# Mixer decay: the source token's sum as ScalarE's bias in four exponentials, one TensorE pass less

**Profile.** The page is one execution under the profiler, slowest core; times in us unless marked ns, Lnnn a source line. Parts: engine busy times, 40 slices in busy tenths (PEclk is TensorE's granted clock), DMA queues, the critical chain, the costliest instruction groups (busy, mean ns, idle before and its releaser), DMA issues.

```text
span 2810.8 us, 49025 instructions; the slowest of 8 cores (2778.0 to 2810.8 us)
## 1 busy us (share of the span) xinstructions
PE 2297.6 (82%) x14378; PEld 1219.8 (43%) x14378; DVE 1440.9 (51%) x2398; ACT 1290.2 (46%) x2394; POOL 808.2 (29%) x1469
## 2 busy tenths in 40 slices
PE   5789896975777799888998899868476459999998
PEld 3334443433444455444554455434254334444444
DVE  1122322124888888787788778853454512222312
ACT  2122322124777777676776677765432222222211
POOL 5211212023755455534444344532200000000100
PEclk9989998987988999989998999989777669999999
DMA  9965645377976455634334532355479671110201
GB/s 177 174 108 80 118 73 99 52 120 134 150 121 147 94 132 151 166 103 157 121 125 130 173 111 103 124 185 203 156 228 223 192 276 56 61 60 31 94 9 53
DMA packets 287375, 356.19 MB, mean 127 GB/s; under 512 B 125686, under 2 KB 221950, under 8 KB 280540
## 3 DMA queue, kind: packets, MB, share of 16 engines
q1 hardware_dynamic: 130460, 288.49, 31.1%
q0 software_dynamic: 156656, 64.56, 21.1%
HBM read 366.25 MB, written 98.04 MB: 165 GB/s over the span
## 4 chain that ended last, share of the span: by engine, by line
PE 46%; DVE 17%; DMA 11%; issue 11%; ACT 9%; POOL 3%; SPq 1%; DVEq 1%; ACTq 0%; another core or an unknown queue 0%; POOLq 0%
PE bank L455 9%; PE bank L458 9%; PE bank L483 6%; PE bank L503 5%; DVE arena L1433 4%; PE bank L674 2%; DVE arena L1480 2%; PE bank L646 2%; DMA arena<-wd 2%; DMA arena<-sss 2%; DVE arena L1696 1%; ACT arena L1119 1%; DMA arena<-xp 1%; DMA xms<-arena 1%; PE bank L656 1%
## 5 line engine op out<-in xcount | busy, mean ns | idle before, releaser
L1433 DVE SCALAR_TENSOR_TENSOR arena<-arena 128x512 f32<-128x512 f32 (+1 forms) x600 | 450.7, 751 | 91.5 <-ACT arena L1019 23.1
L503 PE MATMUL bank<-arena 128*128 128x512 bf16 (+1 forms) x1920 | 416.8, 367 | 71.9 <-POOL arena L1936 31.2
L1404 DVE TENSOR_TENSOR arena<-arena,bank 128x512 bf16<-128x512 f32 x176 | 120.8, 688 | 526.4 <-PE bank L458 492.1
L455 PE MATMUL bank<-arena 128*128 128x512 bf16 x1408 | 343.9, 388 | 35.0 <-DVE arena L1404 11.0
L483 PE MATMUL bank<-arena 128*128 128x512 bf16 (+1 forms) x1496 | 334.9, 382 | 21.0 <-DMA arena<-wd 21.0
L458 PE MATMUL bank<-arena 128*128 128x512 bf16 x1408 | 334.6, 381 | 0.0
L957 ACT ACTIVATE arena<-bank 128x512 f32<-128x512 f32 x176 | 104.5, 597 | 480.5 <-PE bank L455 480.5
L503 PEld LDWEIGHTS bank<-arena 128*128 128x128 bf16 x1920 | 167.5, 103 | 255.4 <-issue 122.7
L483 PEld LDWEIGHTS bank<-arena 128*128 128x128 bf16 (+1 forms) x1496 | 145.7, 99 | 195.4 <-issue 30.1
L455 PEld LDWEIGHTS bank<-arena 128*128 128x128 bf16 x1408 | 135.9, 99 | 199.0 <-issue 53.1
L458 PEld LDWEIGHTS bank<-arena 128*128 128x128 bf16 x1408 | 138.7, 99 | 169.4 <-issue 6.5
(11 more groups left out here) (246 smaller groups left out, 3942.7 us busy)
## 6 DMA issues: line engine op xcount, KB each, us to landing
arena<-uscr SPq DMA_DIRECT2D x160, 512.0 KB, 5.5
arena<-mscr SPq DMA_DIRECT2D x40, 1280.0 KB, 8.4
arena<-x SPq DMA_DIRECT2D x46, 512.0 KB, 4.3
x<-arena SPq DMA_DIRECT2D x32, 512.0 KB, 6.3
o_sss<-arena SPq DMA_DIRECT2D x16, 1024.0 KB, 6.9
arena<-xp SPq DMA_DIRECT2D x30, 512.0 KB, 5.0
uscr<-win POOLq DMA_DIRECT2D x48, 256.0 KB, 7.0
arena<-w2s SPq DMA_DIRECT2D x22, 512.0 KB, 12.3
```

The lines of the kernel that those rows point to most:

```text
L455: ins = pe.matmul(pg[:, :], F["WG"][j][:, k, o:o + 128], F["XNT"][:, k, :], start=k == 0, stop=k == 7)
L503: ins = pe.matmul(p[:, 0:t.T], slot[:, k * 256 + off:k * 256 + off + 128], X[:, k, 0:t.T], start=k == 0, stop=k == 7)
L1404: v.tensor_tensor(out=F["HT"][:, fc, :], in0=F["SG"][fc % 2], in1=BANK[2 * (fc % 2) + 1][:, :], op=ALU.mult).then_inc(*DVEd.up(("ht", ph, ...
L1433: v.scalar_tensor_tensor(out=xc[:, 0:T_], in0=wk[:, kk * sh:kk * sh + T_], scalar=PF[:, base + kk:base + kk + 1], in1=xc[:, 0:T_], op0=ALU ...
```

**Timings so far.**

| what | value |
|---|---|
| time, median of 3 runs | 2811.57 us (2808.58 to 2819.94) |
| the profiled execution's own time | 2811.85 us |
| its span on the slowest core (core 5) | 2810.8 us |
| TensorE matmul busy | 2297.6 us, 82% |
| VectorE busy | 1440.9 us, 51% |
| ScalarE busy | 1290.2 us, 46% |
| GpSimd busy | 808.2 us, 29% |
| share of the chain that ended last | TensorE 46%, VectorE 17%, DMA 11%, issue 11%, ScalarE 9%, GpSimd 3% |
| exponentials on line 1077 | 128, first at 679.0 us, last at 1832.6 us |

**Computes.**

```python
acs = jnp.cumsum(dt * A.reshape(G, R), axis=2)
seg = acs[:, :, :, None] - acs[:, :, None, :]
mask = jnp.tril(jnp.ones((q, q), bool))[:, :, None, None]
lmat = jnp.exp(jnp.where(mask, seg, -jnp.inf))
cb = jnp.einsum('bcign,bcjgn->bcijg', C, B)
w = cb[..., None] * lmat * dt[:, :, None]
y_diag = jnp.einsum('bcijgr,bcjgrp->bcigrp', w, x)
```

**Modification.** The matmul that brought the source token's negated sum into the exponents (line 553) is gone. Once for each tile ScalarE copies the column sums, times -1, from PSUM into a buffer `NACS`, and `lexp` becomes four activations of 128x128, one for each head, each with that head's column as the bias. The mask pass (line 552) and the four passes for the target token (line 555) stay.

```diff
+    NACS = [a.get([128, 4, 32]) for _ in range(2)]
...
             pe.matmul(p[:, :], IDB[:, :], bc(NEGB.unsqueeze(1), [128, 4, 128]), start=True, stop=False, skip_group_check=True)
-            pe.matmul(p[:, :], A3[0:96, s * 128:(s + 1) * 128], bc(INDB[0:96, 32 + 4 * g:36 + 4 * g].unsqueeze(2), [96, 4, 128]), start=False, stop=False, skip_group_check=True)
             for h in range(4):
...
             if n >= 2:
                 a.wait_ge(*DVEd.at("w", (n - 2) // 4, (n - 2) % 4))
-            a.activation(out=LB[s % 2], in_=BANK[4][:, :], func=AF.Exp).then_inc(*ACTd.up(("l", v, s)))
+            t, g = UNITS[v]
+            a.wait_ge(*ACTd.at("nacs", t.i))
+            for h in range(4):
+                a.activation(out=LB[s % 2][:, h * 128:(h + 1) * 128], in_=BANK[4][:, h * 128:(h + 1) * 128], func=AF.Exp,
+                             bias=NACS[t.i % 2][:, s, 4 * g + h:4 * g + h + 1]).then_inc(*(ACTd.up(("l", v, s)) if h == 3 else ACTd.up()))
...
+            a.activation(out=NACS[t.i % 2], in_=where("ee", t.i)[:, 0:384].rearrange("p (a b) -> p a b", a=4)[:, :, 0:32], func=AF.Copy, scale=-1.0).then_inc(*ACTd.up(("nacs", t.i)))
             a.activation(out=EEt[t.i % 2].rearrange("p a b -> p (a b)"), in_=where("ee", t.i)[:, 0:384], func=AF.Exp).then_inc(*ACTd.up(("ee", t.i), ("took", "ee", t.i)))
```

**Outcome.** Slower: a run takes 0.82% more time than it did.

Over six runs each, the changed kernel took 2839.24 us (median; 2827.77 to 2938.24) and the kernel before 2814.11 us (2807.92 to 2820.17). The ratio is 1.0082, with a 95% interval of 1.0054 to 1.0109: about 23 us slower. (In the run of 2938 us the cores of one die showed a lower granted clock; such runs are left out of all ratios, and of the times given with the experiments.)

What follows compares the result with a forecast made beforehand. TensorE was taken as fullest, but held with VectorE and ScalarE by short waits. The gate's loss (0.46 us a unit) and later passes' gain (0.44) cancel; 32 x 0.4 = 13 us stays, making 2824 us, range 2798 to 2852.

Steps and rivals of the forecast that it cites:

- ScalarE's addition: In `lexp`, each exponential of 0.60 us becomes four of 0.32: 0.68 us more, 87 us of ScalarE over 32 units.
- TensorE's saving: In the exponents, 128 passes of 512 columns removed at 0.22 us each: 28 us of TensorE, 0.9 us a unit.
- the third chunk's saved pass: At a stage's second exponent product, the gain falls into TensorE's wait of 1.23 us at line 575.
- passes saved later in the stage: At the third and fourth exponent products, where TensorE runs on, 0.44 us a unit is given back.
- These two cancel: Ahead of the gate 0.46 us a unit is lost; the third and fourth products' 0.44 us offsets it.
- The other three chunks: Their exponentials delay decay and square root ahead of the next unit; 0.4 of 2.0 us a unit stays, 13 us.
- The way to the other side: ScalarE's waits swallow its added work and TensorE's 28 us come off nearly whole: about 2788 us; faster had 0.14.

**Why the prediction was right, and where it was not.**

The prediction was 2824 us, slower by 13 us, with a range of 2798 to 2852 us; the kernel took 2839 us in the median, and by the ratio it was about 23 us slower than before. The direction and the range held, by a sum whose terms were in part wrong: it took ScalarE's addition too large, had nothing for the clock, and let a loss and a gain cancel that did not. That the errors partly made up for each other, inside a range 54 us wide, is luck and not insight. (The mixer below is the stretch from the first decay exponential to the last, 1144.6 us before and 1169.8 after.)

**The main cause.** The exponential of the second chunk stands in ScalarE's order ahead of the evictions of two convolution inputs and of the recurrence gate that TensorE waits for. Written as four it holds ScalarE for 1.0 us instead of 0.5, and the wait ahead of the gate's second product went from 12.6 to 28.3 us in the mean of the six cores with every matmul on record. With only the second chunk of each unit in the new form the kernel was slower by 0.79% (0.46 to 1.11), as much as with all four (0.82%); with only the second chunk back in the old form, 0.21% was left. These two runs show the place. They change everything that stands behind that exponential at once, so that the gate carries the loss, and not an eviction that VectorE needs, is read from the waits.

**TensorE's saving: right in size, wrong in worth.** The forecast took 0.22 us for each of 128 passes, 28 us. With the pass taken out alone (and the source token's sum left out of the exponents) the mixer was 12.8 us shorter. The forecast had the third chunk's saved pass (the second that a stage does) fall into the wait for VectorE, and it did: in the unit looked at that wait grew from 1.23 to 1.44 us. Of the passes saved later in the stage, 0.44 us a unit, the forecast said that they are given back in full. With the four exponentials in, the passes together gave nothing that can be measured: putting them back in every chunk left the time where it was (ratio 1.0090, against 1.0082 without them).

**ScalarE's addition: the term was too large.** The forecast had 0.32 us for each short exponential, 1.28 for four against 0.60 for the wide one, so 0.68 us more and 87 us in all. Four took 1.14 us with their overlap, each starting some 0.25 us after the one before ((1.14 - 0.387)/3, with a median of 387 ns for one). And the 0.60 us of the wide one were counted to its end, though the next instruction started after 0.49; behind the four it started after 1.01, so 0.52 us were added. ScalarE's busy time in the mixer rose from 835.8 to 900.9 us, by 65 us. "ScalarE: Activation LUTs" of the Trainium skill, under "What ACT_TABLE_LOAD costs", gives about 280 ns plus 0.833 ns a column for an activation with a bias from memory, and an overlap of about 93 ns between two in a row. The trace agrees with the first (387 ns for 128 columns) and shows a larger overlap here, 0.13 to 0.14 us.

**"These two cancel": the step that failed.** For the second chunk the forecast had 0.46 us a unit lost ahead of the gate (0.68 for the exponential less 0.22 for the pass), and set against it 0.44 us given back by passes later in the stage, so it was left with nothing. The wait ahead of the gate grew by less than the 0.68 us: 28.3 - 12.6 = 15.7 us over 32 units is 0.49 us each. But with the second chunk alone in the new form, the mixer grew by 25.3 us, 0.79 us a unit and not 0.46. On the six cores with every record idle time rose by 14.7 us, and busy time by 14.0 us although 32 passes (6.9 us) were gone: time lost to the lower clock rose by 21.8 us (51.4 to 73.2), for which the forecast had no term. And the gain that was to cancel the loss did not come, as the run with the passes put back shows.

**The clock.** Before the change, the eight matmuls that follow the two waits of a stage took over 2.3 us in 27 of 216 units, and after it in 99 (1.9 us is full clock); the granted clock over the mixer fell from 0.947 to 0.930. In the unit of the changed kernel that was looked at, TensorE had idled about 1.05 and 1.44 us, with short work between, just before such a fall to 1.2 GHz; with waits of 0.45 and 1.23 us the unit of the kernel before ran on at 2.4 GHz. "TensorE: Matmul & The Clock Gate" of the Trainium skill describes, under "A second HAM failure mode: psum-queue depth-cycling", a kernel in which short idle times between groups of matmuls made the clock swing between its two levels. The trace agrees in kind: eight matmuls took 3.22 us behind the longer waits and 1.89 behind the shorter ones. If so, work taken out beside a wait can cost clock, and these runs agree: with the pass taken out alone such slow units rose to 47; with the four exponentials and the pass kept, they were 49 of 215 at a clock of 0.947; with both halves of the change, 99. But the clock isn't the whole cause: with the pass kept the mean clock was that of before, and the kernel was as slow, its time going into 24 us more idle time and 7 us more busy time with the same matmuls (5 of them at the lower clock). In the changed kernel that idle time is there too, and of the 27.6 us of passes saved 18.6 are paid back as slow matmuls. No run held the clock up with the four exponentials in and the pass out, so this split is read from the traces and is not tested by itself.

**The other three chunks: a small gain was forecast, a loss came.** The forecast left 0.4 us a unit, 13 us, for them, by way of ScalarE's later parts; with the 0.44 us a unit of passes that it had given back there, they came to about -1 us. With the second chunk alone in the old form they cost 7.9 us of mixer, their saved passes included. The trace shows a path that the forecast did not have: TensorE waited 9.9 us instead of 1.7 for the exponent bank, which each next chunk needs. Together with the second chunk's 25.3 us they did not add; all four gave 25.2.

**The way to the other side.** The forecast's way to a faster kernel, with 14% for it, was that ScalarE's waits swallow its added work and leave about 2788 us. ScalarE was idle 27% of the mixer, but at the one place that counted most, between the second chunk's exponent product and the gate, it had no idle time: table load, exponential, two evictions and the gate stand in a row.

**What to carry to other kernels.**

Price an addition to a half-idle engine at the place in its order where somebody waits for what stands behind it: here a quarter of the added work, put in alone, cost as much as all of it. Then price a saving on the full engine the same way, since a pass ahead of a wait brought nothing here, and ask whether the longer pause costs it clock. If only some instances of a change are in a bad place, time the others alone; the sum of two halves timed apart (+15.7 us of mixer) was not the whole (+25.2).

**What was not expected of the hardware.**

Less TensorE work gave hardly less TensorE time: 27.6 us of matmuls fewer, beside a longer wait, lowered the busy time by 5.5 us and the granted clock from 0.947 to 0.930. Short activations in a row overlap by more than a third of one: 387 ns each, started every 0.25 us.
